# A depthwise convolution on TensorE in two token phases, with its results sorted by on-chip transfers

## The diff under test

`RR` is laid out anew: sixteen channels by eight shifts on the 128 partitions, and only every second token, so that a product's 32 output rows are 16 channels times two token phases (even and odd), and a product has 256 columns. A block still takes 32 products: 2 halves of the channels, 4 steps of eight taps, 4 groups. `ush` is kept as even tokens, then odd ones; `uT` is written in that order. The result in PSUM holds channel and phase mixed on the partitions: VectorE evicts one half and ScalarE the other into a temporary tile, and four transfers from on-chip memory to on-chip memory sort it into `cvo`, which is then in phase order; the squares and sums wait for them in a new step `csq`. Later on the gate product reads and writes by phase. `RR` is filled by 8 transfers a block instead of 4. `ORDER` is a new merge of all the steps.

```diff
-RW = 28 + NT
+HT = NT // 2
+RW = HT + 12
...
-            for n in range(8 + LAG):
-                self.put("C", *[("uin", t, n - 1)][:1 <= n < 9], *[("conv", t, n - LAG)][:n >= LAG])
+            for n in range(8 + LAG + 2):
+                self.put("C", *[("uin", t, n - 1)][:1 <= n < 9], *[("conv", t, n - LAG)][:LAG <= n < 8 + LAG])
+                self.put("C", *[("cin", t, n - LAG - 1)][:LAG < n < 9 + LAG], *[("csq", t, n - LAG - 2)][:n >= LAG + 2])
...
-        RR = sb("RR", [128, NRR, 4, RW], BF16)
+        RR = sb("RR", [128, NRR, 8, RW], BF16)
...
+        def moved(t, cc):
+            return cl[cc % 4], cl[cc % 4].of(t, cc, 3)
+        def by_parity(a):
+            return a.rearrange("p (m x) -> p m x", x=2)
+        def from_parts(a):
+            return a.rearrange("p (x m) -> p m x", x=2)
...
-                    pe.wait_ge(rl[cc % NRR], rl[cc % NRR].of(t, cc, 3))
-                    for j in range(8):
-                        for g in range(4):
-                            m = mul(p[32 * g:32 * g + 32, :], lhsT=w[:, cc % 2, g, 32 * j:32 * j + 32], rhs=RR[:, cc % NRR, g, 4 * j:4 * j + NT],
-                                    start=j == 0, stop=j == 7)
+                    pe.wait_ge(rl[cc % NRR], rl[cc % NRR].of(t, cc, 7))
+                    for r in range(2):
+                        for j in range(4):
+                            for q in range(4):
+                                m = mul(p[32 * q:32 * q + 32, HT * r:HT * r + HT], lhsT=w[:, cc % 2, r, j, q, :],
+                                        rhs=RR[:, cc % NRR, 4 * r + q, 4 * j:4 * j + HT], start=j == 0, stop=j == 3)
...
-                    out = lnB[:] if cc == 0 else fill_tile("sq", "conv", t, cc)
+                    out = fill_tile("ev", t, cc)
+                    f_(out=out[:, HT:NT], in_=bank("cv", t, cc)[:, HT:NT], func=AF.Identity, scale=0.5,
+                       bias=cols[:, C_DWB2, cc:cc + 1]).then_inc(cva.h, cva.mark(t, cc))
+                elif kind == "csq":
+                    t, cc = st[1:]
+                    act.wait_ge(*moved(t, cc))
+                    out = lnB[:] if cc == 0 else fill_tile("sq", "csq", t, cc)
...
-                    stt(out=out, in0=tile("glu", t, cc)[:, 0:N], scalar=1.0, in1=bank("ga", t, cc)[:, 0:N], op0=ALU.add, op1=ALU.mult).then_inc(uk.h, uk.mark(t, cc))
+                    stt(out=from_parts(out), in0=by_parity(tile("glu", t, cc)[:, 0:N]), scalar=1.0, in1=by_parity(bank("ga", t, cc)[:, 0:N]), op0=ALU.add, op1=ALU.mult).then_inc(uk.h, uk.mark(t, cc))
...
-                    tsc(out=cvo[:, cc, :], in0=bank("cv", t, cc)[:, :], scalar1=0.5, scalar2=cols[:, C_DWB, cc:cc + 1], op0=ALU.mult,
+                    out = fill_tile("ev", t, cc)
+                    tsc(out=out[:, 0:HT], in0=bank("cv", t, cc)[:, 0:HT], scalar1=0.5, scalar2=cols[:, C_DWB, cc:cc + 1], op0=ALU.mult,
                         op1=ALU.add).then_inc(cv.h, cv.mark(t, cc))
...
-                        z = tile(y, t, dc)
-                        stt(out=z, in0=z, scalar=1.0, in1=bank(p, t, dc)[:, :], op0=ALU.add, op1=ALU.mult).then_inc(gp_.h, gp_.mark(p, t, dc))
+                        z, b = tile(y, t, dc), bank(p, t, dc)[:, :]
+                        if p == "ppc":
+                            z, b = by_parity(z), from_parts(b)
+                        stt(out=z, in0=z, scalar=1.0, in1=b, op0=ALU.add, op1=ALU.mult).then_inc(gp_.h, gp_.mark(p, t, dc))
...
-                    b0 = HALO + t * NT - 31
-                    for k in range(4):
-                        dma(out=RR[32 * k:32 * k + 32, cc % NRR, :, :],
-                            in_=ush_d[cc][:, b0 + k:b0 + k + RW].rearrange("(g c) t -> c g t", g=4)).then_inc(y.h, y.mark(t, cc, k))
+                    b0 = (HALO + t * NT) // 2 - 15
+                    for s in range(8):
+                        dma(out=RR[16 * s:16 * s + 16, cc % NRR, :, :],
+                            in_=ush_d[cc][:, s % 2, b0 + s // 2:b0 + s // 2 + RW].rearrange("(g c) m -> c g m", g=8)).then_inc(y.h, y.mark(t, cc, s))
+                elif kind == "cin":
+                    t, cc = st[1:]
+                    y = cl[cc % 4]
+                    sp.wait_ge(cva, cva.of(t, cc))
+                    for x in range(2):
+                        for r in range(2):
+                            dma(out=cvo[64 * r:64 * r + 64, cc, HT * x:HT * x + HT],
+                                in_=tile("ev", t, cc)[x:128:2, HT * r:HT * r + HT]).then_inc(y.h, y.mark(t, cc, 2 * x + r))
```

More of the change, by code:

```diff
@@ L27 @@
 MAIN, EVERY = (0, 1, 2, 3), (4, 5, 0, 1, 2, 3)
-C_FFN1, C_MIX, C_FFN2, C_FIN, C_DWB, C_LNG, C_LNB, C_GBC, C_GBA = range(9)
+NCOL = 10
+C_FFN1, C_MIX, C_FFN2, C_FIN, C_DWB, C_LNG, C_LNB, C_GBC, C_GBA, C_DWB2 = range(NCOL)
 FFNS = [(0, 0), (0, 1), (0, 2), (1, 0), (0, 3), (1, 1), (1, 2), (1, 3), (1, 4)]
@@ L113 @@
 ORDER = """
[L114 to L119, removed]
+6N3XNF2NF3NF3HNH3N2F2NH2G2H5GHGFGXF2H3FH2FG2F2GHG2HFH2XHF4G2H4F2HT3G2FH2G2H2FGH4TG4TN3T2HT2F6TG2FTNGHGF2NG2HG2
+NFHG2MF3MF4M2F5MF7MF2MF2MAFMFAF2CA2MACF2MCACMCMC2M2C2AMCMCMCAC2A4CACF5CFA3C2FCXC2F2CFA2C2FCA2C2F2CA2C2FAM2A3CM
+ACFCA6MT5MTM7T10MF3MPM3PTM3FMF4MF2MF3MF3MA2CMA2MA2FA3CA3CMAMAM2A3C2FCA5CA7CF2CA2CF2C2F2CA2F2CAC2FAXC2FACFA4FA5
+C3FCFCAFAM2FMFMOM4OTXT2M2T2M2TNT3M4N2TN5MFMT7MFM4F5M2F6MF3M2F2MAMA2CFA2MACMA4CFA3CMCAM5CACMFA3CFAFAF4CFCAX6C2F
+A2F2CACPC2FCAC2FAPCF2P2CA2C2FCF2M2A2FACFMF2M3TF3MT4M3TM2TMT2MF8MF4M2FMFM2F9M2F3MCA2FA2MAFCFCAMA3CMACACM2CA4CAC
+FCFMFCFACA5CP3CFCFA2CFA2CACFPCPCA2CFCP2C2FAC4FA2CM2FA3OFMC2OACFA14M2F7MFM2FM14FPFPF2P3F2O5F2O15FO13FO2F3O2F6O
 """
@@ L225, in temps @@
     if kind == "conv":
+        return [(("ev",) + st[1:], ("csq",) + st[1:])]
+    if kind == "csq":
         return [(("sq",) + st, st)] if st[2] else []
@@ L345, in build_nc @@
     w2_d = dt("w2", [4, 128, 2048], F32, kind="ExternalInput").ap()
-    cols_d = dt("cols", [128, 9, 8], F32, kind="ExternalInput").ap()
+    cols_d = dt("cols", [128, NCOL, 8], F32, kind="ExternalInput").ap()
     misc_d = dt("misc", [128, 32], F32, kind="ExternalInput").ap()
@@ L352, in build_nc @@
     wdc_d = dt("wdc", [32, 128, 1408], BF16, kind="Internal").ap()
-    ush_d = dt("ush", [8, 128, TL], BF16, kind="Internal").ap()
+    ush_d = dt("ush", [8, 128, 2, TL // 2], BF16, kind="Internal").ap()
     steps = schedule()
@@ L405, in build_nc @@
         onesf = sb("onesf_sb", [128, 128], F32)
-        cols = sb("cols_sb", [128, 9, 8], F32)
-        hcols = sb("hcols_sb", [128, 9, 8], F32)
+        cols = sb("cols_sb", [128, NCOL, 8], F32)
+        hcols = sb("hcols_sb", [128, NCOL, 8], F32)
         misc = sb("misc_sb", [128, 32], F32)
@@ L451, in block @@
             if key[0] == "W":
-                return s.rearrange("p (x g c) -> p x g c", x=2, g=4)
+                return s.rearrange("p (x r j q c) -> p x r j q c", x=2, r=2, j=4, q=4)
             return s.rearrange("p (k c) -> p k c", k=8)
@@ L487, in build_nc @@
         uk = sem("uk")
-        cv = sem("cv")
+        cv, cva = sem("cv"), sem("cva")
+        cl = sems("cl", 4)
         csq = sem("csq")
@@ L526, in bank_free @@
             if k == "cv":
-                return cv, cv.of(*r)
+                return cva, cva.of(*r)
             if k == "sc":
@@ L544, in tile_free @@
             k, r = name[0], name[1:]
+            if k == "ev":
+                return moved(*r)
             if k == "gu":
@@ L549, in tile_free @@
             if k == "sq":
-                return (ca, ca.of("q", *r[1:])) if r[0] == "conv" else (ak, ak.of(*r))
+                return (ca, ca.of("q", *r[1:])) if r[0] == "csq" else (ak, ak.of(*r))
             if k in ("r1", "r2"):
@@ L1131, in pool_program @@
                         tt(out=qa[:, qc, :], in0=tile("r1", "q", t, qc), in1=tile("r2", "q", t, qc), op=ALU.add).then_inc(rk.h, rk.mark("q", t, qc))
-                elif kind == "conv":
+                elif kind == "csq":
                     t, cc = st[1:]
                     if cc:
-                        pool.wait_ge(cv, cv.of(t, cc))
+                        pool.wait_ge(*moved(t, cc))
                         if cc == 1:
+                            pool.wait_ge(*moved(t, 0))
                             if t == 0:
@@ L1143, in pool_program @@
                         pool.wait_ge(csq, csq.of(t, cc))
-                        tt(out=lnB[:], in0=lnB[:], in1=tile("sq", "conv", t, cc), op=ALU.add).then_inc(ca.h, ca.mark("q", t, cc))
+                        tt(out=lnB[:], in0=lnB[:], in1=tile("sq", "csq", t, cc), op=ALU.add).then_inc(ca.h, ca.mark("q", t, cc))
                 elif kind == "at":
@@ L1215, in sp_program @@
                     N, b0 = hi - lo, lo if t == H else HALO + t * NT
-                    dma(out=ush_d[cc][:, b0:b0 + N], in_=uT[:, u % NU, 0:N]).then_inc(ul[u % NU].h, ul[u % NU].mark(u))
+                    dma(out=ush_d[cc][:, :, b0 // 2:(b0 + N) // 2], in_=uT[:, u % NU, 0:N].rearrange("p (x m) -> p x m", x=2)).then_inc(ul[u % NU].h, ul[u % NU].mark(u))
                 elif kind == "uin":
@@ L1310, in _pack_shared @@
```

(13 more changed lines are left out.)

## The program it belongs to

```python
CONV_WIDTH = 31
def causal_depthwise_conv(u, w, b):
    # u (B, S, C), w (CONV_WIDTH, C), b (C,): out[t] = sum_k w[k] * u[t - (K-1) + k]
    ...
    return out + b.astype(u.dtype)

def conformer_conv_branch(glu_a, glu_b, dw_w, dw_b, ln_g, ln_b, w_proj):
    u = glu_a * jax.nn.sigmoid(glu_b)                  # GLU, (B, S, D_CONV)
    u = causal_depthwise_conv(u, dw_w, dw_b)
    u = jax.nn.silu(layernorm(u, ln_g, ln_b))          # channel norm + swish
    return u @ w_proj                                   # (B, S, D_MODEL)
...
        merged = (jax.nn.sigmoid(g_conv + gb_conv) * conv_out
                  + jax.nn.sigmoid(g_attn + gb_attn) * attn_out)
        x = x + merged @ w_out[l]
```

## Where the time went without the edit

| | before |
|---|---|
| time, median of 3 | 1655.36 us |
| span of the profiled execution, slowest core | 1656.0 us |
| spans of the 8 cores | 1645.2 to 1656.0 us |
| mean granted TensorE clock of the cores | 0.991 to 0.996 |
| TensorE products, busy | 1595.9 us (96%), 9238 |
| VectorE / ScalarE / GpSimd busy | 761.7 / 556.0 / 481.1 us |
| DMA packets, bytes | 114748, 303.56 MB |

### Its profile

The page is one execution under the profiler, slowest core; times in us unless marked ns, Lnnn a source line. Parts: engine busy times, 40 slices in busy tenths (PEclk is TensorE's granted clock), DMA queues, the critical chain, the costliest instruction groups (busy, mean ns, idle before and its releaser), DMA issues.

```text
span 1656.0 us, 28011 instructions; the slowest of 8 cores (1645.2 to 1656.0 us)
## 1 busy us (share of the span) xinstructions
PE 1595.9 (96%) x9238; PEld 749.7 (45%) x9238; DVE 761.7 (46%) x1277; ACT 556.0 (34%) x1277; POOL 481.1 (29%) x542
## 2 busy tenths in 40 slices
PE   5999999999999998999999999999998999999997
PEld 2545555544444443444444444444443444444445
DVE  2322233455773446674444676632447673213222
ACT  4311122433441424353434344413333352221212
POOL 0111123233352343534131243413315541202002
PEclk9999999999999999999999999999999999999999
DMA  8999779889578579896753673556579776435647
GB/s 196 208 211 175 142 130 173 205 192 237 174 179 200 180 194 216 191 195 130 247 186 130 198 205 108 178 169 174 161 210 235 147 248 194 151 124 173 197 125 244
DMA packets 114748, 303.56 MB, mean 183 GB/s; under 512 B 14320, under 2 KB 38128, under 8 KB 114416
## 3 DMA queue, kind: packets, MB, share of 16 engines
q1 hardware_dynamic: 94496, 234.41, 45.3%
q0 software_dynamic: 19392, 66.27, 26.4%
q10 hardware_dynamic: 720, 1.09, 0.2%
HBM read 307.09 MB, written 67.17 MB: 226 GB/s over the span
## 4 chain that ended last, share of the span: by engine, by line
PE 83%; DMA 6%; DVE 4%; issue 3%; POOL 2%; ACT 1%; SPq 0%; DVEq 0%; ACTq 0%; POOLq 0%
PE ps L607 57%; PE ps L642 15%; PE ps L741 3%; PE ps L681 2%; DMA wac<-ws 2%; PE psb L607 2%; DMA ush<-uT 1%; PE psb L705 1%; DMA S<-xT 1%; PE ps L692 1%; PE ps L718 1%; DMA ws<-wdc 1%; DVE xnF L936 1%; POOL acc L1113 1%; DVE cq L1070 1%
## 5 line engine op out<-in xcount | busy, mean ns | idle before, releaser
L607 PE MATMUL ps<-xnF,ws 128*128 128x512 bf16 x2464 | 550.3, 381 | 6.9 <-DMA ws<-wall 4.1
L607 PEld LDWEIGHTS ps<-xnF,ws 128*128 128x128 bf16 x2464 | 238.4, 98 | 304.2 <-issue 29.8
L607 PE MATMUL ps<-xnM,ws 128*128 128x512 bf16 x1568 | 354.6, 380 | 0.1
L642 PE MATMUL ps<-Hb,ws 128*128 128x512 bf16 (+2 forms) x1408 | 275.4, 355 | 5.5 <-DMA ws<-wdc 2.6
L607 PEld LDWEIGHTS ps<-xnM,ws 128*128 128x128 bf16 x1568 | 151.6, 98 | 183.2 <-issue 7.8
L811 ACT ACTIVATE tm<-ps 128x512 f32<-128x512 f32 (+1 forms) x198 | 109.9, 558 | 368.4 <-PE ps L607 362.7
L642 PEld LDWEIGHTS ps<-Hb,ws 128*128 128x128 bf16 x1408 | 130.4, 98 | 145.5 <-issue 14.7
L950 DVE TENSOR_TENSOR Hb<-tm,ps 128x512 bf16<-128x512 f32 x96 | 65.8, 687 | 222.4 <-PE ps L607 207.0
L1113 POOL TENSOR_TENSOR acc<-acc,tm 128x512 f32<-128x512 f32 (+2 forms) x63 | 75.3, 1196 | 303.2 <-ACT tm L767 294.1
L607 PE MATMUL ps<-cq,ws 128*128 128x512 bf16 (+2 forms) x992 | 143.0, 298 | 0.0
L767 ACT ACTIVATE tm<-X 128x512 f32<-128x512 f32 (+2 forms) x91 | 54.1, 596 | 212.8 <-DVE X L962 180.5
(11 more groups left out here) (162 smaller groups left out, 1543.6 us busy)
## 6 DMA issues: line engine op xcount, KB each, us to landing
ws<-wac SPq DMA_DIRECT2D x225, 512.0 KB, 4.6
ws<-wall POOLq DMA_DIRECT2D x77, 512.0 KB, 9.8
wac<-ws SPq DMA_DIRECT2D x70, 512.0 KB, 7.9
ws<-wdc SPq DMA_DIRECT2D x80, 352.0 KB, 3.6
RR<-ush SPq DMA_DIRECT2D x128, 135.0 KB, 5.5
ws<-wd POOLq DMA_DIRECT2D x48, 352.0 KB, 7.7
wdc<-ws SPq DMA_DIRECT2D x32, 352.0 KB, 8.2
X<-xT SPq DMA_DIRECT2D x28, 256.0 KB, 9.8
```

Of the source, the lines that this page charges most:

```text
L607: m = mul(p[:, 0:N], lhsT=w[:, c, sub * 128:sub * 128 + 128], rhs=rhs[:, c, 0:N], start=c == 0, stop=c == 7)
L642: m = mul(p[:, 0:N], lhsT=w[:, j, :], rhs=h[:, fc, lo:hi], start=fc == 0, stop=fc == NFC - 1)
```

## Timing with the edit

The kernel after the change took 1735.3 us in the median, against 1656.0 us for the kernel before on the same chip.

A forecast was written before the change was run, and what follows sets the result against it. The prediction took TensorE to set the end, busy for 96% of the span and carrying 83% of the last chain. It summed 1655.4 - 24 saved on products + 4 of new waits to about 1635 us, range 1622 to 1652.

The forecast's parts named there:

- New waits, put at 3 to 5 us: On TensorE: waits for weights and for attention steps that lose some covering work would add 3 to 5 us.
- The saving on the products: Convolution products on TensorE: 0.65 to 0.85 us saved on each of 32 blocks, 21 to 27 us.
- The 1.25 us: One block's 32 products if issue decides: four at 35 ns make 140 ns a step, near 1.25 us with the tail.
- The rival that no issue comes faster than 61 ns: Convolution products: issue stays at 61 ns a product, so nothing is saved; about 1662 us, slower given 0.09.
- Added work is mostly beside the path: Other engines and queues: about 14 us more on ScalarE, 110 us more of SyncE's queue, mostly off the path.
- The sorting: After the convolution: 128 more transfers, part of 110 us more of SyncE's queue at some 0.43 us each.
- The halved evictions: Convolution results: ScalarE takes half of each eviction, about 14 us more; VectorE gives up as much.
- The strongest way to the other side: Convolution: issue stays at 61 ns, nothing saved, added transfers hold weights up; about 1662 us, slower given 0.09.

## Afterwards

### Why the prediction was wrong

**Main cause.** The kernel became slower because of the work laid around the product, not because of the product: TensorE, the engine that sets the end, was idle for 141.3 us in place of 60.1, and with the sorting, the new order, the later squares, the scattered write and the added transfers all left out the changed kernel took about 1657 us in place of 1730. The largest part found in the changed kernel is the sorting of the results by four transfers a block. Without these transfers alone the changed kernel took about 1705 us in place of 1730; in a form with the old merge of steps and an ordered write, leaving them out was worth 48 us (ratio to before 1.0521, then 1.0229). The second part is the new merge of steps, which gives the sorting a place: alone in the kernel before it cost 33 us. The two are not the whole. That the sorting acts by its latency (0.58 us to issue a transfer, a median of 5.3 us to its landing, and squares and sums behind it in engines that work in order) is argued and not shown: ScalarE waited 140.0 us for a block's results where it had waited 119.2, but GpSimd only 50.0 us where it had waited 81.8.

**New waits, put at 3 to 5 us: this is the step that failed.** The forecast ran: TensorE sets the end, so what is taken from it is time off the end unless new waits give it back, and new waits for weights and attention come to 3 to 5 us. TensorE was idle for 81 us more. The waits that grew most were for the convolution's input (0.9 to 22.4 us), for the normalised probabilities of attention (11.0 to 25.4 us), for their transposes (5.4 to 15.3 us) and for the scores to be copied out (1.8 to 9.7 us). Even with the shorter products and as little else of the change as possible (no sorting, an ordered write, as many transfers as before, the old order) the step fails: TensorE was busy for 22.9 us less and idle for 18.2 us more, and the ratio to before was 1.0013 (1.0001 to 1.0025). The page's 96% busy is an average. The convolution is interleaved with attention, 16.5 of the 18.2 us lie in the stretches that hold it, and the wait for the probabilities went from 11.0 to 18.1 us. This fits a loss of cover: the long products had given the softmax on VectorE, ScalarE and GpSimd time to finish. It is not shown alone, since ScalarE also took over half of each eviction in that run. The forecast named this loss and made it too small.

**The saving on the products: right in size, in the changed kernel partly by luck.** I forecast 21 to 27 us. The products went from 62.8 to 38.5 us, 24.3 less. One block's 32 products took 1.06 us at the full clock; I had put 1.05 us if the stream of columns decides and 1.25 if the issue does. Six of the 32 blocks ran at a granted clock of 0.50, the lower level of 1.2 GHz, and took 1.90 us; with the shorter products nearly alone, the saving was 28.0 us, just above the forecast. The 1.25 us rested on a misreading, that narrow products came every 35 ns. That was their busy time over their number, and it counts the tail of each short series. In the kernel before:

```profile
374.52 0.55 PE L607 MATMUL ps<-cq,ws 128*128 128x32 bf16 x16
...
374.92 0.61 PE L692 MATMUL ps<-ident_sb,Pr 128*128 128x128 bf16 x8
```

Sixteen of them start between 374.52 us and the next product at 374.92 us, one every 25 ns. The Trainium skill, "TensorE: Matmul & The Clock Gate", section "Wait — 56ns, not 53.3ns?", puts a floor of about 25 ns from start to start, however small the product; this case's trace agrees. In a block after the change, taking off the 0.27 us of a single product leaves 0.79 us for 31 starts, again about 25 ns, so here the trace does not tell whether the stream or the issue decides. The rival that no issue comes faster than 61 ns is refuted.

**"Added work is mostly beside the path": wrong in three terms.**

- The gated write was not in the sum at all. Scattered over two halves of its bf16 tile it took 2439 ns in place of 686, 56 us more of VectorE. Put alone into the kernel before it cost about 23 us; mended in the kernel after it gave back about 3 us, within the uncertainty, and with the old merge about 12. The cost is real and mostly hidden behind longer waits in the changed kernel.
- The sorting was counted as time of SyncE's queue alone. With the same bytes, half the issues for the convolution's input and the sorting issued by ScalarE, two of three runs stayed near 1727 us and the third took 1752, although the wait for that input fell from 22.4 to 10.7 us on the core compared. So SyncE's queue is not shown to be the cause; but ScalarE, which evicts half of each block, was burdened in its place.
- The new merge of steps had no term. Alone in the kernel before it cost 33 us (ratio 1.0205), some 5 us of it at the start, where TensorE waited 8.2 us in place of 3.0 for the history tile's norm. Yet with the old merge the changed kernel took 1754.0 us, more than with the new. So the merge costs time where there is nothing to sort and gains some where there is; how much of the latter is owed to the way in which I attached the sorting to the old steps is not known.

The halved evictions were sized about right for ScalarE (15.1 us against 14), but VectorE gave up only 7.9 us (23.6 to 15.7), not as much.

**The strongest way to the other side** gave 1662 us, from no saving on the products and weights that come late. The products did get shorter, and TensorE's one wait for weights from their first copy was 5.0 us against 4.1: the direction was right and the cause was not.

**The clock.** TensorE's products outside the convolution took 15.6 us more (8.7 us saved in all, 24.3 on the convolution). The granted clock fell with the gaps: 0.969 on the slowest core against 0.991, and 0.87 in the stretch from 1300 to 1400 us, where TensorE was busy for 76 us. Parts of it ran at the lower of its two levels, 1.2 GHz in place of 2.4, after TensorE had been idle. Busy us of TensorE, its weight loads, VectorE, ScalarE and GpSimd, then clock, DMA share and GB/s, in one such part:

```profile
1340.00:1350.00 10.00, 4.67 (x22) 1.92 (x20) 8.14 (x10) 1.78 (x4) 5.77 (x5) 0.99 1.03 203
1350.00:1360.00 10.00, 9.06 (x62) 4.06 (x64) 0.79 (x2) 1.63 (x3) 4.06 (x5) 0.67 1.00 286
```

So idle time was paid for a second time.

Two ledgers, in medians or from ratios: with the merge first, 1655 to 1689 (merge) to 1730 us (body); with the body first, 1657 (products alone) to 1694 (eight input transfers a block and later squares) to 1742 (sorting) to 1754 (scattered write) to 1730 (new merge). The parts depend on the order in which they are put in, since one wait hides another. Open is how the 37 us of the second step divide between the doubled input transfers and the later squares. TensorE's waits point to the squares first: for a tile's last sums it waited 21.6 us where it had waited 0.2, and for the convolution's input 13.0 us where it had waited 3.6. Open as well is what the sorting would cost if neither SyncE nor ScalarE had to issue it.

### What to carry to other kernels

In an interleaved kernel a product can also be cover for other work: before counting a saving on the bottleneck engine, look in that very stretch for what it would wait for next. Give a rearrangement of results a price for its way (here four transfers a block, 25 to 48 us) and for the steps that must move to hide it (here 33 us), and not only for the queue that issues it. Give each access pattern that changes its own row, a scattered write above all.

### What the runs showed of the hardware

VectorE's 512-element product with a bf16 output in which neighbours go to two places 512 bytes apart took 2439 to 2451 ns, against 686 to 689 ns in order; the same product read at every second fp32 element from on-chip memory and from PSUM, and written in order, took 689 ns. The later gate product, with its fp32 output in order, took 680 to 690 ns, with its PSUM operand read alternately from two places 1 KiB apart in half of the cases, and 687 ns in the mean as before. So here the write pays and the reads do not. The Trainium skill, "Advanced Engine Details and Errata", section "SBUF Cachelines", says that accesses which leave a 16-byte line each time are penalised; this case's trace agrees for the write, 3.6 times as long.

A transfer into `RR` of eight rows for 16 partitions took about as long to issue as one for 32 (medians 429 and 449 ns; 432 ns before, with four longer rows), and a sorting transfer that reads every second partition 582 ns. So halving what a transfer into `RR` carries did not halve the queue's time for it.
